# Convolution stage of an encoder trunk: matrix loads on ScalarE's queue, a second buffer for convolved values, pool columns of both blocks ahead of the convolutions

**Trace summary.** The page is one execution under the profiler, slowest core; times in us unless marked ns, Lnnn a source line. Parts: engine busy times, 40 slices in busy tenths (PEclk is TensorE's granted clock), DMA queues, the critical chain, the costliest instruction groups (busy, mean ns, idle before and its releaser), DMA issues.

```text
span 2293.6 us, 41500 instructions; the slowest of 8 cores (2270.9 to 2293.6 us)
## 1 busy us (share of the span) xinstructions
PE 2056.5 (90%) x15304; PEld 1314.1 (57%) x15304; DVE 887.7 (39%) x1591; ACT 882.9 (38%) x1520; POOL 316.0 (14%) x604
## 2 busy tenths in 40 slices
PE   2989999898999998889999879989899858988896
PEld 0444444655444446545555656767667647877785
DVE  3662111545512126462213553216632444236422
ACT  2362111655411128371113753119722344249421
POOL 1101101100120011102111102112121102122120
PEclk9999999999999999999999989999999989999998
DMA  6536605723473275437427347656394766676584
GB/s 136 151 63 99 100 7 100 191 43 83 64 127 54 39 161 108 86 62 125 73 50 198 54 86 129 109 106 97 58 191 76 153 148 113 129 139 104 89 156 88
DMA packets 123596, 237.61 MB, mean 104 GB/s; under 512 B 16256, under 2 KB 38912, under 8 KB 123392
## 3 DMA queue, kind: packets, MB, share of 16 engines
q0 software_dynamic: 85920, 181.20, 47.7%
q1 hardware_dynamic: 37472, 53.66, 7.1%
HBM read 397.80 MB, written 9.44 MB: 178 GB/s over the span
## 4 chain that ended last, share of the span: by engine, by line
PE 67%; ACT 10%; DVE 9%; issue 6%; DMA 5%; SPq 3%; DVEq 0%; ACTq 0%; POOLq 0%
PE ps L381 62%; DMA w<-ffn_w 3%; DVE hn L1009 2%; SPq L1453 2%; PE ps L368 1%; DVE hT L1022 1%; ACT cs L799 1%; PE ps L458 1%; SPq L1461 1%; DMA inv_sb<-invcnt 1%; DMA a<-a_st 1%; ACT L714 1%; DVE tA L1105 1%; DVE hT L1009 1%; ACT L859 1%
## 5 line engine op out<-in xcount | busy, mean ns | idle before, releaser
L381 PE MATMUL ps<-hn,w 128*128 128x256 bf16 (+3 forms) x6464 | 1066.0, 325 | 42.4 <-DVE hn L1009 21.7
L381 PEld LDWEIGHTS ps<-hn,w 128*128 128x128 bf16 x6464 | 634.4, 99 | 456.9 <-issue 84.6
L381 PE MATMUL ps<-h,w 128*128 128x512 bf16 (+3 forms) x2464 | 400.8, 322 | 16.5 <-DMA w<-ffn_w 16.0
L1163 DVE TENSOR_TENSOR h<-ps,tmp 128x512 bf16<-128x512 f32 (+3 forms) x308 | 169.0, 549 | 577.2 <-PE ps L381 558.8
L827 ACT ACTIVATE tmp<-ps 128x512 f32<-128x512 f32 (+3 forms) x308 | 148.7, 484 | 591.0 <-PE ps L381 588.0
L1365 POOL DMA_DIRECT2D w<-ffn_w x364 | 192.4, 529 | 1328.9 <-PE ps L381 1311.3
L381 PEld LDWEIGHTS ps<-h,w 128*128 128x128 bf16 x2464 | 240.1, 98 | 169.4 <-issue 19.8
L706 ACT ACTIVATE sqr<-hT 128x512 bf16<-128x512 f32 (+3 forms) x288 | 145.1, 529 | 466.3 <-DVE hT L1022 460.1
L1022 DVE TENSOR_TENSOR hT<-hT,ps 128x512 f32<-128x512 f32 (+3 forms) x224 | 120.9, 544 | 395.4 <-PE ps L381 395.2
L368 PE MATMUL ps<-sqr,onesb 128*128 128x512 bf16 (+3 forms) x288 | 85.4, 348 | 68.8 <-ACT sqr L706 67.8
L1009 DVE SCALAR_TENSOR_TENSOR hn<-hT,par_sb,rstd 128x512 bf16<-128x512 f32 (+3 forms) x208 | 118.4, 629 | 46.5 <-ACT rstd L716 46.5
(11 more groups left out here) (149 smaller groups left out, 1526.6 us busy)
## 6 DMA issues: line engine op xcount, KB each, us to landing
w<-ffn_w POOLq DMA_DIRECT2D x308, 256.0 KB, 5.8
w<-ffn_w POOLq DMA_DIRECT2D x56, 704.0 KB, 8.5
w<-hg_w_in POOLq DMA_DIRECT2D x112, 256.0 KB, 9.6
w<-cp_w_in POOLq DMA_DIRECT2D x60, 256.0 KB, 9.1
w<-cp_w_out POOLq DMA_DIRECT2D x40, 256.0 KB, 7.6
cwa<-conv_w SPq DMA_DIRECT2D x17, 576.0 KB, 9.9
hT<-xT SPq DMA_DIRECT2D x4, 2048.0 KB, 17.7
cwb<-conv_w SPq DMA_DIRECT2D x11, 576.0 KB, 17.2
```

The lines of the kernel that those rows point to most:

```text
L381: ins = pe.matmul(out, lhs(k), rhs(k), start=first and i == 0, stop=last and i == len(ks) - 1)
L1163: dve.tensor_tensor(h1[:, j, cols(m, s)], ps[:, banks.of["up_b", m, l, j, s], 0:n], tmp[:, i % 4, 0:n], ALU.mult).then_inc(f_h1.h, f_h1.ma ...
```

**Timings so far.**

| | before |
|---|---|
| time, median of 3 runs (lowest to highest) | 2292.96 us (2289.16 to 2307.51) |
| profiled execution: its own time, its span | 2295.12 us, 2293.6 us (core 1) |
| spans of the even cores 0, 2, 4, 6 | 2274.1, 2270.9, 2272.2, 2271.5 us |
| spans of the odd cores 1, 3, 5, 7 | 2293.6, 2285.2, 2290.6, 2286.2 us |
| busy on core 1: TensorE, VectorE, ScalarE, GpSimd | 2056.5 (90%), 887.7 (39%), 882.9 (38%), 316.0 (14%) us |
| core 1's five convolution stages with the output projection, about | 103, 112, 101, 94, 112 us |
| TensorE busy in them | 93.6, 101.1, 88.5, 75.5, 74.9 us |
| granted TensorE clock in them | 0.95, 0.95, 0.95, 0.93, 0.88 |

**Reference program.**

```python
def conv_pool_mixer(h, w_in, dw_w, dw_b, ln_g, ln_b, pool_w, pool_scale, w_out):
    z = h @ w_in
    a_val, a_gate, u = z[..., :512], z[..., 512:1024], z[..., 1024:]
    a = a_val * sigmoid(a_gate)
    a = causal_depthwise_conv(a, dw_w, width=31) + dw_b
    a = silu(layernorm(a, ln_g, ln_b))            # over the 512 channels
    # u: 4 groups of columns, trailing mean over 2/4/8/16 frames minus the token
    p = einsum('btgc,gcd->btgd', trailing_mean(u) - u, pool_w) * pool_scale
    return concatenate([a, p]) @ w_out

# the trunk: h += mixer0(rmsnorm(h)); h += swiglu_ffn(rmsnorm(h))
#            h += hgrn2(rmsnorm(h));  h += swiglu_ffn(rmsnorm(h)); final rmsnorm
```

**Change tried.** The pool columns of both blocks are projected ahead of the convolutions, and ScalarE copies them out in that order. Block 1's convolved values go to `tmp` instead of `cv`, and VectorE's wait for block 0's swish goes away. The four (after a full pass) or two (after a state pass) matrices, and the store of the last pass's second block, are issued from ScalarE; the load that follows that store moves behind both blocks' regrouping transfers. Two smaller moves: in the output projection the sums of squares of block 0 come two at a time from the sixth tile on, and in a state pass's recurrence TensorE's transposes come ahead of the `i` projection.

```diff
+            cv_of = lambda s: tmp if s else cv
@@ TensorE, inputs
                     for q in range(4):
                         pooled(q, 0, 4 + q)
+                    for q in range(4):
+                        pooled(q, 1, 4 + q)
                     for g in range(4):
                         convolved(m, g, 0)
                         if g:
                             ln_sums(m, g - 1, 0)
-                    for q in range(4):
-                        pooled(q, 1, 6 + q % 2)
-                        if q == 0:
-                            ln_sums(m, 3, 0)
+                    ln_sums(m, 3, 0)
                     for g in range(4):
                         convolved(m, g, 1)
@@ TensorE, out_proj
-                            if mo >= 2:
+                            if l == 0 and s == 0:
+                                for c in range(2 * mo - 10, 2 * mo - 8) if mo >= 5 else ():
+                                    norm_sum((m, "ffn", l, s), c, 4)
+                            elif mo >= 2:
                                 norm_sum((m, "ffn", l, s), mo - 2, 4 + s)
@@ TensorE, recurrence of a state pass
+                            transposes(m, u - 2)
                             heads(i, m, u, 0, 1)
-                            transposes(m, u - 2)
                             heads(increments, m, u - 2, 0, 1)
@@ ScalarE, inputs
+                        if after_full(m) and p == 0:
+                            w.wait_ge(cw_out, 7)
+                            w.wait_ge(n_hn, m, "mix", 0, 1, 7)
+                            conv_weights_in(m, 4)
+                        if after_state(m) and p == 3:
+                            w.wait_ge(cw_out, 7)
+                            conv_weights_in(m, 6)
+                    if after_full(m):
+                        w.wait_ge(n_hn, m - 1, "fin", 0, 1, 7)
+                        t0 = t0_of[m - 1] - t0_of[first_full] + N[m - 1]
+                        act.dma_start(out=yT[:, :, t0:t0 + N[m - 1]], in_=hT[:, :, cols(m - 1, 1)]).then_inc(...)
...
-                    for q in range(4):
-                        pooled(q, 0)
+                    for s in range(2):
+                        for q in range(4):
+                            pooled(q, s)
                     for g in range(4):
                         convolved(m, g, 0)
-                    pooled(0, 1)
                     ln_rstd(m, 0)
-                    for q in range(1, 4):
-                        pooled(q, 1)
-                        swish(m, 0, q - 1)
-                    swish(m, 0, 3)
+                    for g in range(4):
+                        swish(m, 0, g)
...
+                def conv_weights_in(m, first):
+                    for e in range(first, 8):
+                        act.dma_start(out=cw_part(e), in_=cw_d[e]).then_inc(...)
@@ VectorE, convolved (swish and ln_chunk take cv_of(s) as well)
-                    if s:
-                        w.wait_ge(ca_a, m, 0, g)
-                    dve.tensor_tensor(four(cv[:, g, 0:N[m]]), ...)
+                    dve.tensor_tensor(four(cv_of(s)[:, g, 0:N[m]]), ...)
@@ SyncE
-                    if after_state(m):
-                        conv_weights_in(m, range(6, 8), h_tr, m - 1, 7)
-                    if after_full(m):
-                        w.wait_ge(n_hn, m, "mix", 0, 1, 7)
-                        conv_weights_in(m, range(cw_built(m), 8), g_mm, m, "gate", 0, 0)
-                    if after_full(m):
-                        store_y(m - 1, 1)
                     by_phases(m, 0)
-                    if after_full(m):
-                        w.wait_ge(y_out[1], m - 1)
-                        load_x(m, 1, hT, x_h)
...
                     by_phases(m, 1)
+                    if after_full(m):
+                        w.wait_ge(y_out[1], m - 1)
+                        load_x(m, 1, hT, x_h)
```

More of the change, by code:

```diff
@@ L283, in passes @@
             cw_out = sem("cw_out")
-            cw_in = [sem("cw_in%d" % g) for g in range(4)]
+            cw_in = [sem("cw_in%d" % g) for g in range(3)]
+            cw_in_act = [None, None, sem("cw_in_act2"), sem("cw_in_act3")]
             a4_in = [sem("a4_in%d" % s) for s in range(2)]
@@ L455, in convolved @@
                         if j % 2 == 0:
-                            w.wait_ge(*((d_mk, m, 2 * g + j // 2) if 2 * g < cw_built(m) else (cw_in[g], m)))
+                            w.wait_ge(*((d_mk, m, 2 * g + j // 2) if 2 * g < cw_built(m) else (cw_in_act[g] if g == 3 or after_full(m) else cw_in[g], m)))
                         for d in range(9):
@@ L756, in inputs @@
                                 heads(copies_kT, m - 1, 3, 0, 1)
+                        if after_full(m) and p == 0:
[8 more added lines that the diff above has]
+                        t0 = t0_of[m - 1] - t0_of[first_full] + N[m - 1]
+                        act.dma_start(out=yT[:, :, t0:t0 + N[m - 1]], in_=hT[:, :, cols(m - 1, 1)]).then_inc(y_out[1].h, y_out[1].mark(m - 1, by=16))
                     def pooled(q, s):
@@ L776, in inputs @@
                     ln_rstd(m, 1)
+                def conv_weights_in(m, first):
+                    for e in range(first, 8):
+                        act.dma_start(out=cw_part(e), in_=cw_d[e]).then_inc(cw_in_act[e // 2].h, cw_in_act[e // 2].mark(m, by=16))
                 def convolved(m, g, s):
-                    src = cv[:, g, 0:N[m]]
+                    src = cv_of(s)[:, g, 0:N[m]]
                     w.wait_ge(cv_ev, m, g, s)
@@ L798, in swish @@
                         i = 4 * g + j
-                        ins = act.activation(dst[:, g, j, :], cv[:, g, j * tq:(j + 1) * tq], AF.Silu, bias=LNB[:, i:i + 1], scale=LNG[:, i:i + 1])
+                        ins = act.activation(dst[:, g, j, :], cv_of(s)[:, g, j * tq:(j + 1) * tq], AF.Silu, bias=LNB[:, i:i + 1], scale=LNG[:, i:i + 1])
                     ins.then_inc(ca_a.h, ca_a.mark(m, s, g))
@@ L1117, in convolved @@
                     w.wait_ge(cv_mm, m, g, s)
-                    if s:
-                        w.wait_ge(ca_a, m, 0, g)
                     four = lambda ap: ap.rearrange("p (j t) -> p j t", j=4)
-                    dve.tensor_tensor(four(cv[:, g, 0:N[m]]), four(ps[:, banks.of["conv", m, g, s], 0:N[m]]), DWB[:, 4 * g:4 * g + 4].unsqueeze(2).to_broadcast([128, 4, tq]), ALU.add).then_inc(cv_ev.h, cv_ev.mark(m, g, s))
+                    dve.tensor_tensor(four(cv_of(s)[:, g, 0:N[m]]), four(ps[:, banks.of["conv", m, g, s], 0:N[m]]), DWB[:, 4 * g:4 * g + 4].unsqueeze(2).to_broadcast([128, 4, tq]), ALU.add).then_inc(cv_ev.h, cv_ev.mark(m, g, s))
                 def ln_statistics(m, s):
@@ L1133, in ln_chunk @@
                     tq = TQ[m]
-                    c = cv[:, g, 0:N[m]].rearrange("p (j t) -> p j t", j=4)
+                    c = cv_of(s)[:, g, 0:N[m]].rearrange("p (j t) -> p j t", j=4)
                     w.wait_ge(ln_ac, m, s, "rs")
@@ L1439, in store_y, with conv_weights_in @@
                     sp.dma_start(out=yT[:, :, t0:t0 + N[m]], in_=hT[:, :, cols(m, s)]).then_inc(y_out[s].h, y_out[s].mark(m, by=16))
-                def conv_weights_in(m, es, *ready):
+                def conv_weights_in(m):
                     w.wait_ge(cw_out, 7)
-                    w.wait_ge(*ready)
-                    for e in es:
+                    w.wait_ge(h_mm, m - 1, "f", 1, 0)
+                    for e in range(6):
                         sp.dma_start(out=cw_part(e), in_=cw_d[e]).then_inc(cw_in[e // 2].h, cw_in[e // 2].mark(m, by=16))
@@ L1489, in sp_program @@
                             load_x(m + 1, s, hT, x_h)
-                        conv_weights_in(m + 1, range(6), h_mm, m, "f", 1, 0)
+                        conv_weights_in(m + 1)
                         continue
```

**After the run.** Run time stayed within half a per cent, down by 0.33%.

The changed kernel takes 2287.98 us (median of 20 runs, the lowest 2283.76), the kernel before 2293.89 us in as many: a ratio of 0.9967, 95% interval 0.9955 to 0.9979. In some executions of either kernel the cores of a die run at a lower clock; the ratios leave those out, and without them the medians are 2285.59 and 2293.28 us. So the change is worth 6 to 8 us, where about 20 were forecast.

The account below looks back on a forecast made before the run. TensorE was taken to bound the kernel. Stages -5, earlier transposes -5, later sums of squares -5 and clock -5 us made some 20 us, so 2273 us, with a range of 2250 to 2298.

Parts of the forecast that it names:

- The gap behind LayerNorm would open: Block 1's pool columns, about 7 us at 512 frames, moved ahead, delay the first convolution where nothing was waited for.
- The stages' sum: For an odd core, stage by stage, about +5, +3, +1, -3 and -11 us, so -5.
- The last stage, -11 us: Regrouping after a full pass: ScalarE's queue removes 6 to 9 us of wait, block 1's pool columns fill the rest.
- The transposes, -5 us, at most 13.7: Earlier transposes in the recurrence can give at most 13.7 us; ScalarE's order keeps much of it, so -5.
- The later sums of squares, -5 us: Later sums of squares of block 0 in the output projection give about -5 us.
- Clock, -5 us: Fuller stages give TensorE a little clock, -5 us.
- The rival that the prediction named: Longer gap lowers TensorE's clock; output projection starts at half speed, 5 to 6 us in each of five stages: about 2302 us.
- Even cores, as much as the odd ones: Even cores, 20 us shorter already, have two passes after a full one and lose about as much; odd ones still set time.

**Why the prediction was right in kind and wrong in size.**

The forecast was some 20 us less, and 6 to 8 came of it. The kernel got faster by luck: the main part of the change, the pool columns of block 1 ahead of the convolutions, cost time, and a swap of two lines in the recurrence, forecast at 5 us, won more than the whole. On the odd cores, which set the time, putting TensorE's transposes ahead of the `i` projection gains about 14 us: alone on the old kernel it measured 2279.55 and 2281.21 us against 2294.64, and with it put back the changed kernel took 2300.02 us, slower than before (1.0035 of it, 1.0021 to 1.0048). Projecting block 1's pool columns ahead of the convolutions loses 12 to 17 us: alone it measured 1.0053 of before, and with it put back the changed kernel went from 0.9967 to 0.9894 (0.0053 and 0.0073 of 2294 us). The queue move, the second buffer and the later sums were not run alone; by difference they make up the rest, 4 to 10 us gained (1.0053 less 1.0035 with the columns ahead and without the transposes, which is within the intervals; 0.9938, from two runs, less 0.9894 without the columns and with the transposes).

The terms of the sum, one by one:

- **The gap behind LayerNorm would open: right.** The prediction said that the pool columns, about 7 us at 512 frames, lay in the gap in which TensorE waits for LayerNorm of block 0, and that moving them would cost where nothing was waited for. In the first pass, where the regrouped values are not waited for, the convolutions started 22.63 us after the first regrouping issue, and not 15.7 to 15.9. TensorE's wait for the copies behind LayerNorm went from 18.7 to 36.8 us on core 1 and back to 18.3 with the columns put back. The stages' sum was +5, +3, +1, -3 and -11 us for an odd core's five passes. With the transposes put back, so with all that this sum was about, the passes measured +5.9, +3.2, +1.3, -3.7 and +0.4 us. Four of five hold, within the scatter of up to 3 us from run to run.
- **The last stage, -11 us: the step that failed.** It took the shorter queue for 6 to 9 us and let the columns fill the rest. The pass measured +0.4 us with the transposes put back and -2.5 with the full change. Counted from the last down projection, its convolutions started at 39.1 us before (mean of the four odd cores) and at 37.4 us after; in a second run of the same stage, that with the transposes put back, at 40.4. The wait at the queue did go, but core 1's, from which it was priced, was the longest: the first issue had taken 6.21, 1.85, 4.99 and 4.10 us on cores 1, 3, 5 and 7, and takes 0.59. And the transfers landed no sooner: the last one 5.38, 8.44, 4.46 and 6.90 us after its issue before, 5.06, 8.05, 10.24 and 7.17 after, and 8.94 to 12.26 with the transposes put back. Two things keep the transfers waiting. The matrices and the store share the DMA engines with them from the other queue as well: with these left out, the convolutions started 4.3 us earlier in this pass (33.1). The Trainium skill says as much: in "DMA: Bandwidth & Descriptors", section "Issuing engines are not separate DMA queues", transfers started by different engines run on the same 16 DMA engines and interleave, and starting them from several engines saves only the issuer's time. The trace agrees: on core 0's second pass the first issue fell from 10.03 to 0.58 us and the landing rose from 3.90 to 11.53 (7.76 with the columns put back), with the DMA engines' share at 0.94 before and 1.09 after. And the columns ahead lengthen the landing: with them alone put back it was 4.25, 5.01, 5.78 and 3.11 us, and the convolutions started at 35.6. The columns free weight slots early, so that 1 MB of FFN weights is loaded in the same stretch; whether they lengthen the landing in this way was not isolated.
- **The transposes, -5 us, at most 13.7: mis-sized.** Alone they took 3.9, 4.6 and 5.1 us off the three passes that follow a state pass, 13.6 in all. The forecast looked at one wait, for the copies of the transposed keys, and supposed that ScalarE's order would keep most of it. That wait fell from 13.7 to 4.0 us; the one behind it, for the copies of the `i` projection, 7.3 us, went as well, against a new one of 6.3 us. The other part is clock: before, the next 32 matmuls took 9.62 us on core 1 and 7.97 to 8.04 on the other odd cores, behind idle stretches of 3.7 and 1.33 us; after, 7.07 us on all four behind shorter ones.
- **The later sums of squares, -5 us: not there.** From the first output-projection matmul to the last, the odd cores' passes took 37.9, 39.1, 34.2, 28.6 and 28.2 us before and 38.0, 39.0, 34.2, 28.4 and 28.8 after. TensorE's wait for the squares fell by 5.9 us on core 1, and a wait of 10.0 us for ScalarE's copies at the pool map, absent before, took its place: the engine ran ahead to the next thing that ScalarE had not done yet.
- **Clock, -5 us: given back.** On core 1 it rose in the recurrence, from 0.92 to 0.99, and fell from 0.96 to 0.91 in the stretch where the gap had opened. Over the whole execution the odd cores' mean granted clock went from 0.965 to 0.966; with the columns put back it was 0.971. The rival that the prediction named, 2302 us because the output projection would start at half speed, has a time near that of the columns alone (2307.39 us), but its mechanism is not seen: the output projection took as long as before in all five passes (the figures stand above), and in core 1's second stage the first convolutions behind the gap took 0.43 us longer. What the columns cost there is the idle gap itself.
- **Even cores, as much as the odd ones: wrong.** Their spans fell by 1 to 6 us, from 2270.9 to 2274.1 down to 2265.8 to 2270.8. They have no state pass, so the transposes give them nothing, and their first pass got 3.5 us longer. They did not set the time, so this cost nothing.

Together the stages came to about +7 us in place of -5, the transposes to -14 in place of -5, and sums and clock to nothing of their own in place of -10: about -7, and not -20. The size failed because the gains were summed from waits, each taken away by itself, while the engines behind those waits (ScalarE's chain, the DMA engines) stayed as late as they were.

**What to carry to other kernels.**

Work that fills a wait should be moved only after pricing the place it leaves: here 7 us of matmuls left a gap that was bounded by two other engines, in every pass, for a wait that was long in one. Before counting a transfer's queue time as gained, look at what else its new timing will meet: bulk on another queue and the columns' own move, which also releases weight loads early, lengthened the landing on the even cores by most of what the queue had cost (7.6 of 9 us on core 0). And of a bundle of edits the least conspicuous can carry it; runs that do or undo one part showed that two lines were worth more than the whole.

**What was not expected of the hardware.**

A transfer's issue on SyncE's queue can hold the queue for long behind bulk: 1.85 to 10.03 us for the first 34 KB or smaller regrouping transfer behind matrices and a store in the kernel before, and up to 16.24 us with the columns ahead alone, against 0.58 to 0.59 us on every core with these on ScalarE's queue. It may also go with what other cores load: it grew from 10.03 to 15.49 us on core 0 where two odd cores moved 155 to 159 GB/s in the stretch of that issue, and not 2 to 34; no run isolates that. And short idle stretches cost more than themselves: behind 3.7 and 1.33 us of idling 32 matmuls of 512 columns ran 0.90 to 2.55 us longer on the four odd cores (7.97 to 9.62 against 7.07), on core 1 at a granted clock of 0.73, between the two levels of 1.2 and 2.4 GHz.
